# One hybrid encoder step: the five order tables and the PSUM banks drawn anew

### What does this kernel compute?

```python
# layer 0: sliding-window attention and a gated delta rule, gated, one output projection
z = rms_norm(h, norm_g) @ w_in
a_q, a_k, a_v, a_g, b_qkv, b_g, b_beta, b_alpha = split_cols(z, AB_WIDTHS)
q = rms_norm(a_q, q_norm); k = rms_norm(a_k, k_norm)
o_a = swa_prompt(q, k, v, sinks) * jax.nn.silu(a_g)          # or swa_sample
c, new_hist = causal_conv(b_qkv, conv_hist, conv_w)          # 4 taps, SiLU
o_b, s_new = gated_delta_rule(bq, bk, bv, beta, g, s0, chunk)
o_b = rms_norm(o_b, o_norm) * jax.nn.silu(b_g)
y = h + jnp.concatenate([o_a, o_b], axis=-1) @ w_out
# layer 1: pooled stream
z = rms_norm(h, norm_g) @ w_in
u, gate = z[..., :C_WIDTH], z[..., C_WIDTH:]
pooled = trailing_means(u, (2, 4, 8, 16)) - u                # four channel groups
mixed = einsum('btgc,gcd->btgd', pooled, w_grp) * scale
y = h + (mixed * jax.nn.silu(gate)) @ w_out
```

### What does the change do?

The words of the five tables are put in another order and the banks are assigned anew. The same pieces are there, 802 on TensorE, 691 on ScalarE, 675 on VectorE, 231 on GpSimd and 191 on SyncE, and no function is touched. On TensorE 659 pieces stand at another place, by at most 25 places, and 663 write other banks. On ScalarE 564 move (at most 35 places), on VectorE 508 (at most 17), on GpSimd 169 and on SyncE 157. The diff, cut to the heads of the tables and the end of TensorE's:

```diff
 ORDER_PE = """
-NB.1:1 NB.2:5 PC.1.0.0:7 PC.1.0.1:6 PC.1.0.2:1 PC.1.0.3:4 NB.0:7 PC.0.0.0:6 PC.1.1.0:3 PC.1.1.1:0 PC.1.1.2:1 PC.1.1.3:4 PC.0.1.0:7
-PC.1.2.0:6 PC.1.2.1:5 PC.1.2.2:4 PC.1.2.3:1 PC.0.2.0:3 PQ.0:2 DT.0.0:3 PK.0:7 PQ.1:6 PK.1:3 PQ.2:0 PK.2:1 AT.0:5 MX:2 MY:2 AS.0.0.0:6
+NB.1:1 NB.2:6 PC.1.0.0:3 NB.0:0 PC.1.0.1:7 PC.1.0.2:4 PC.1.0.3:6 PC.0.0.0:2 PC.1.1.0:1 PC.1.1.1:5 PC.1.1.2:0 PC.1.1.3:2 PC.0.1.0:6
+PC.1.2.0:5 PQ.0:0 PC.1.2.1:2 PC.1.2.2:3 PC.1.2.3:6 DT.0.0:7 PK.0:4 PC.0.2.0:2 PQ.1:7 PQ.2:6 PK.1:3 MX:1 PK.2:5 AT.0:2 MY:1 AS.0.0.0:2
...
-EP.14.1:1 EP.15.0:4 EP.15.1:2 EM.14.1:7 EG.15.0:5 E2.16:7 EO.14.0:0 EU.16.0:6 EO.14.1:0 EU.16.1:4 EG.15.1:7 EM.15.0:1 EM.15.1:2 EG.16.0:3
-EP.16.0:5 EG.16.1:0 EM.16.0:1 EP.16.1:6 EO.15.0:7 EO.15.1:3 EM.16.1:4 EO.16.0:0 EO.16.1:7
+EP.14.1:7 EM.14.0:3 EU.16.0:5 EP.15.0:6 EM.14.1:4 EU.16.1:3 EM.15.0:0 EP.15.1:4 EO.14.0:5 EO.14.1:3 EG.15.1:5 EP.16.0:0 EP.16.1:1
+EM.15.1:2 EG.16.0:7 EM.16.0:6 EG.16.1:0 EO.15.0:4 EO.15.1:7 EM.16.1:4 EO.16.0:2 EO.16.1:3
 """
 ORDER_ACT = """
-NA.1 NA.2 NB.1 NB.2 NA.0 NB.0 CA.1.0.0 CA.1.0.1 CA.1.0.2 CA.1.0.3 CB.1.0.0 PC.0.0.0 CA.0.0.0 CB.1.0.1 CA.0.0.1 CB.0.0.0 CA.0.0.2 CA.0.0.3
+NA.1 NB.1 NA.2 NB.2 NA.0 NB.0 CA.1.0.0 CA.1.0.1 CA.1.0.2 CB.1.0.0 CA.1.0.3 PC.0.0.0 CB.1.0.1 CA.0.0.0 CA.0.0.1 CA.0.0.2 CA.0.0.3 CB.0.0.0
...
 ORDER_DVE = """
-NB.1 NB.2 TP.1.0.0.0 TP.1.0.0.1 TP.1.0.0.2 NB.0 TP.1.0.1.0 TP.1.0.1.1 TP.1.0.1.2 TP.0.0.0.0 TP.0.0.0.1 TP.0.0.0.2 TP.0.0.1.0 TP.0.0.1.1
+NB.1 NB.2 NB.0 TP.1.0.0.0 TP.1.0.0.1 TP.1.0.0.2 TP.1.0.1.0 TP.1.0.1.1 TP.1.0.1.2 TP.0.0.0.0 TP.0.0.0.1 TP.0.0.0.2 TP.0.0.1.0 TP.0.0.1.1
...
 ORDER_POOL = """
-LD.7 LD.13 LD.0 LD.1 LD.2 LD.3 NA.1 NA.2 NA.0 LD.4 LD.5 HO.0.0 CB.1.0.0 CB.1.0.1 CB.0.0.0 LD.6 HO.0.1 CB.0.0.1 ...
+LD.7 LD.13 LD.2 NA.1 LD.0 LD.1 LD.3 NA.2 NA.0 LD.5 CB.1.0.0 HO.0.0 LD.4 CB.1.0.1 CB.0.0.0 LD.6 CB.0.0.1 CB.1.1.0 HO.0.1 CB.1.1.1 CB.0.1.0
...
 ORDER_SP = """
-LI.1 LI.3 LI.2 LI.9 LI.0 LI.4 LI.10 NA.1 LI.6 LI.7 LI.11 LI.8 LI.12 LI.5 NA.2 NA.3 NA.5 NA.4 SW.2 MX SW.3 CB.2.0.3 ...
+LI.9 LI.3 LI.1 LI.2 LI.0 LI.4 LI.10 NA.1 LI.6 LI.7 LI.11 LI.12 NA.2 LI.5 LI.8 SW.2 NA.3 MX NA.4 SW.3 SW.4 AC.0 SW.5 PK.0 NA.5 CB.2.1.3
...
```

More of the change, by code:

```diff
@@ new lines @@
+PC.1.2.0:5 PQ.0:0 PC.1.2.1:2 PC.1.2.2:3 PC.1.2.3:6 DT.0.0:7 PK.0:4 PC.0.2.0:2 PQ.1:7 PQ.2:6 PK.1:3 MX:1 PK.2:5 AT.0:2 MY:1 AS.0.0.0:2
+NB.3:3 AS.0.0.1:1 AS.0.0.2:0 AS.0.0.3:7 NB.4:2 AS.0.0.4:6 AS.0.1.0:0 AS.0.1.1:4 AT.1:5 AV.0.0:6 DY2.0:2 AS.0.1.2:7 AS.0.1.3:1 G.0.0:6
+DK.0.0:72 DG.0.0:0 AS.0.1.4:1 G.0.1:6 PC.2.0.0:3 AV.0.1:2 DV.0:4 AS.1.0.0:0 L1.0:7 G.1.0:1 AS.1.1.0:2 LR.0.2:5 AC.0:7 AT.2:4 PC.2.0.1:0
+PQ.3:2 PK.3:6 AV.1.0:4 PC.2.0.2:7 PC.2.0.3:4 PC.2.1.0:3 PQ.4:0 LX.0.2:54 LR.0.4:1 AV.1.1:7 DT.1.0:2 PC.2.1.1:6 LX.0.4:74 LR.0.8:5
@@ new lines @@
+AS.2.0.0:7 LX.0.8:55 PK.4:1 DW.0.0:4 DT.1.1:6 PC.2.1.2:7 AS.2.0.1:3 PC.2.1.3:5 G.2.0:3 G.1.1:2 AV.2.0:6 AS.2.1.0:0 SW.0:75 AS.2.1.1:6
+PC.2.2.0:1 SW.1: DY2.1:6 PC.2.2.1:0 DG.1.0:6 SW.2: DG.1.1:6 DV.1:2 AT.3:6 AV.2.1:3 SW.3: DK.1.0:45 G.2.1:1 DK.1.1:52 AS.3.0.0:0 NB.5:6
+PC.2.2.2:7 AS.3.0.1:3 SK.0:6 PC.2.2.3:5 L1.1:0 AT.4:6 AS.3.1.0:4 AS.3.1.1:3 LR.1.2:0 SO:4 AV.3.0:0 AC.1:2 SK.1:6 PQ.5:5 NB.6:7 PK.5:1
+LX.1.2:34 SK.2:7 LR.1.4:6 PQ.6:3 LX.1.4:46 PC.3.0.0:2 LR.1.8:7 AS.4.0.0:1 SK.3:0 PC.3.0.1:5 PC.3.0.2:6 LX.1.8:41 PC.3.0.3:0 LR.1.16:4
@@ new lines @@
+AS.4.0.1:2 LX.1.16:47 PC.3.1.0:1 PC.3.1.1:2 AC.2:6 LR.1.32:7 G.3.0:4 LX.1.32:56 AV.3.1:0 PK.6:7 PC.3.1.2:5 LC1.1:1 PC.3.1.3:2 LC2.1:0
+G.4.0:4 DT.2.0:0 DW.1.0:2 AC.3:1 AV.4.0:5 DW.1.1:3 PC.3.2.0:6 PC.3.2.1:0 DT.2.1:1 G.3.1:2 AS.4.1.0:7 AS.4.1.1:4 SA.1.0:50 SB.1.0:17 AT.5:6
+G.4.1:2 NB.7:3 DY2.2:0 NB.8:7 DG.2.0:4 DG.2.1:5 AV.4.1:3 PC.3.2.2:0 PC.3.2.3:6 AS.5.0.0:7 DK.2.0:13 AS.5.0.1:1 AS.5.1.0:4 PC.4.0.0:7
+DK.2.1:41 SA.1.1:50 AV.5.0:6 AS.5.1.1:3 AT.6:4 L1.2:5 SB.1.1:21 PC.4.0.1:0 PQ.7:2 AS.6.0.0:5 PK.7:4 AS.6.0.1:1 LR.2.2:5 G.5.0:3 LX.2.2:61
@@ new lines @@
+AS.6.1.0:5 DV.2:7 LR.2.4:6 PC.4.0.2:0 AS.6.1.1:3 PC.4.0.3:7 LX.2.4:16 AV.5.1:2 OC.0.0:5 PC.4.1.0:4 PC.4.1.1:6 LR.2.8:3 AT.7:0 PC.4.1.2:1
+PC.4.1.3:7 G.6.0:3 AC.4:4 PC.4.2.0:6 LX.2.8:25 PQ.8:4 LR.2.16:2 PK.8:0 PC.4.2.1:3 LX.2.16:52 PC.4.2.2:1 AS.7.0.0:5 LR.2.32:7 G.5.1:2
+LX.2.32:53 AV.6.0:6 PC.4.2.3:7 LC1.2:0 G.6.1:5 NB.9:0 LC2.2:1 AS.7.0.1:7 NB.10:6 DW.2.0:4 DW.2.1:2 AV.6.1:3 AC.5:1 DT.3.0:0 G.7.0:7
+PC.5.0.0:2 PC.5.0.1:5 OC.1.0:0 AC.6:4 DT.3.1:6 SA.2.0:31 PC.5.0.2:7 PC.5.0.3:6 AS.7.1.0:5 AS.7.1.1:3 PQ.9:0 PK.9:1 AV.7.0:4 SB.2.0:25
@@ new lines @@
+AT.8:3 PC.5.1.0:7 PC.5.1.1:6 G.8.0:5 PC.5.1.2:4 AS.8.0.0:2 AS.8.0.1:0 O.0.0:3 DY2.3:7 PC.5.1.3:2 AS.8.1.0:1 DG.3.0:6 DG.3.1:7 G.7.1:3
+DK.3.0:14 AV.7.1:7 PQ.10:2 DK.3.1:56 DV.3:4 SA.2.1:17 AT.9:5 L1.3:6 AS.8.1.1:3 PC.5.2.0:0 LR.3.2:1 PC.5.2.1:6 AV.8.0:4 SB.2.1:75 LX.3.2:13
+LR.3.4:1 AS.9.0.0:7 NB.11:3 AS.9.0.1:4 LX.3.4:51 G.8.1:7 AS.9.1.0:5 AC.7:4 LR.3.8:0 NB.12:6 PC.5.2.2:4 AV.8.1:3 PC.5.2.3:1 AS.9.1.1:0
+LX.3.8:53 PK.10:7 LR.3.16:6 G.9.0:0 LX.3.16:36 PC.6.0.0:5 LR.3.32:3 PC.6.0.1:4 AC.8:6 LX.3.32:31 PC.6.0.2:2 PC.6.0.3:7 LC1.3:0 PQ.11:6
@@ new lines @@
+AV.9.0:3 LC2.3:0 PC.6.1.0:4 DW.3.0:1 DT.4.0:7 AV.9.1:2 DW.3.1:0 DT.4.1:3 PC.6.1.1:5 PK.11:2 AT.10:7 G.10.0:1 G.9.1:3 PC.6.1.2:7 PC.6.1.3:4
+AS.10.0.0:1 NB.13:5 AC.9:1 G.10.1:3 AS.10.0.1:0 AS.10.1.0:7 PC.6.2.0:2 NB.14:1 AV.10.0:6 AS.10.1.1:5 DY2.4:4 PC.6.2.1:0 PQ.12:7 AT.11:6
+PC.6.2.2:5 PC.6.2.3:1 DG.4.0:4 PK.12:6 AV.10.1:3 PC.7.0.0:4 G.11.0:3 AS.11.0.0:0 DG.4.1:2 AS.11.0.1:5 PC.7.0.1:1 PQ.13:2 AS.11.1.0:0
+AS.11.1.1:6 AT.12:5 DK.4.0:03 PK.13:4 DK.4.1:07 AC.10:1 PC.7.0.2:3 AS.12.0.0:6 AV.11.0:0 AS.12.0.1:5 L1.4:1 PC.7.0.3:7 PQ.14:6 LR.4.2:0
@@ new lines @@
+O.0.1:1 AS.12.1.0:3 PC.7.1.0:0 LX.4.2:71 AS.12.1.1:5 AV.11.1:3 LR.4.4:7 PC.7.1.1:4 PC.7.1.2:3 LX.4.4:25 PK.14:7 DV.4:1 PC.7.1.3:2 AC.11:0
+LR.4.8:4 PC.7.2.0:5 LX.4.8:14 G.12.0:0 AV.12.0:1 PC.7.2.1:3 PC.7.2.2:2 PC.7.2.3:4 G.11.1:1 AT.13:3 G.12.1:5 NB.15:0 AS.13.0.0:2 NB.16:3
+AS.13.0.1:4 AV.12.1:2 AS.13.1.0:4 AS.13.1.1:0 PC.8.0.0:3 PC.8.0.1:4 LR.4.16:7 AT.14:1 AV.13.0:6 O.1.0:0 LX.4.16:72 PC.8.0.2:1 PC.8.0.3:5
+OC.1.1:3 PQ.15:7 SA.3.0:26 PK.15:4 AC.12:2 LR.4.32:3 O.1.1:0 PQ.16:1 SB.3.0:05 PC.8.1.0:2 AS.14.0.0:6 PC.8.1.1:3 OC.2.0:5 PK.16:0 O.2.0:4
@@ new lines @@
+AS.14.0.1:7 G.13.0:5 PC.8.1.2:6 AV.13.1:1 PC.8.1.3:2 G.14.0:7 PC.8.2.0:0 PC.8.2.1:3 SA.3.1:45 LX.4.32:21 G.13.1:6 AC.13:2 AS.14.1.0:7
+AV.14.0:1 AS.14.1.1:5 PC.8.2.2:0 AT.15:4 SB.3.1:37 G.14.1:1 LC1.4:5 AS.15.0.0:4 PC.8.2.3:2 AS.15.0.1:7 G.15.0:5 LC2.4:7 O.2.1:4 AV.14.1:3
+AS.15.1.0:0 DW.4.0:7 AS.15.1.1:6 DT.5.0:2 AC.14:3 DT.5.1:5 OC.2.1:6 DW.4.1:0 O.3.0:4 AV.15.0:1 SA.4.0:03 O.3.1:6 AT.16:3 G.16.0:7
+SB.4.0:02 G.15.1:3 AV.15.1:4 AS.16.0.0:0 AS.16.0.1:1 O.4.0:6 OC.3.0:4 DY2.5:1 DG.5.0:5 DG.5.1:2 O.4.1:7 DK.5.0:05 AS.16.1.0:6 G.16.1:1
@@ new lines @@
+DK.5.1:20 O.5.0:4 O.5.1:0 L1.5:5 E2.0:2 DV.5:7 AS.16.1.1:1 LR.5.2:3 SA.4.1:46 EU.0.0:2 LX.5.2:10 E2.1:6 EG.0.0:5 LR.5.4:6 EU.0.1:2
+OC.3.1:0 EG.0.1:6 LX.5.4:05 SB.4.1:31 EP.0.0:7 LR.5.8:0 EU.1.0:4 LX.5.8:07 EP.0.1:5 E2.2:3 LR.5.16:1 O.6.0:2 LX.5.16:07 AV.16.0:4
+AV.16.1:5 EG.1.0:3 LR.5.32:2 EM.0.0:7 EM.0.1:4 LX.5.32:65 EU.1.1:1 LC1.5:0 EG.1.1:6 LC2.5:3 EO.0.0:4 DT.6.0:7 DW.5.0:2 DW.5.1:1 EU.2.0:5
+DT.6.1:4 SA.5.0:63 EP.1.0:7 AC.15:2 OC.4.0:1 EO.0.1:0 EG.2.0:6 SB.5.0:27 EU.2.1:1 EP.1.1:4 DY2.6:2 EG.2.1:5 DG.6.0:0 EM.1.0:7 EM.1.1:3
@@ new lines @@
+O.6.1:4 DG.6.1:6 O.7.0:3 DK.6.0:41 DK.6.1:07 O.7.1:2 EO.1.0:6 L1.6:1 OC.4.1:2 EP.2.0:0 EO.1.1:3 EP.2.1:7 E2.3:1 SA.5.1:04 LR.6.2:3 O.8.0:7
+EM.2.0:0 AC.16:2 EU.3.0:4 SB.5.1:65 EG.3.0:1 EM.2.1:3 O.8.1:7 LX.6.2:50 EG.3.1:6 LR.6.4:0 EO.2.0:5 LX.6.4:02 EO.2.1:3 E2.4:4 EP.3.0:1
+LR.6.8:0 EU.3.1:6 LX.6.8:50 EU.4.0:3 EM.3.0:1 LR.6.16:7 EP.3.1:2 EU.4.1:4 LX.6.16:52 DV.6:7 EM.3.1:6 EP.4.0:3 LR.6.32:2 EG.4.0:0 EO.3.0:1
+LX.6.32:62 EO.3.1:7 LC1.6:5 DT.7.0:6 EM.4.0:0 OC.5.0:5 LC2.6:3 E2.5:2 EP.4.1:4 EG.4.1:7 DW.6.0:2 DW.6.1:5 EU.5.0:1 DT.7.1:2 EU.5.1:3
@@ new lines @@
+EG.5.0:6 SA.6.0:52 O.9.0:4 EM.4.1:1 OC.5.1:2 O.9.1:0 O.10.0:2 DY2.7:5 DG.7.0:4 O.10.1:0 EP.5.0:2 SB.6.0:75 E2.6:1 DG.7.1:2 EP.5.1:0
+EG.5.1:4 DK.7.0:63 EO.4.0:2 DK.7.1:75 EO.4.1:1 SA.6.1:57 L1.7:3 EM.5.0:6 EU.6.0:0 SB.6.1:15 LR.7.2:2 EG.6.0:7 LX.7.2:02 EG.6.1:4 EM.5.1:6
+EP.6.0:2 OC.6.0:1 LR.7.4:3 EU.6.1:0 EO.5.0:7 DV.7:6 LX.7.4:13 O.11.0:4 LR.7.8:1 EO.5.1:2 EP.6.1:5 LX.7.8:71 E2.7:0 EM.6.0:6 LR.7.16:4
+O.11.1:7 LX.7.16:25 EU.7.0:0 LR.7.32:5 EU.7.1:4 LX.7.32:65 EM.6.1:7 EG.7.0:1 LC1.7:4 EG.7.1:6 LC2.7:3 EO.6.0:4 DW.7.0:3 DW.7.1:2 E2.8:7
@@ new lines @@
+EO.6.1:1 EP.7.0:3 DT.8.0:5 OC.6.1:0 DT.8.1:6 EU.8.0:4 EP.7.1:1 EG.8.0:5 EM.7.0:6 EM.7.1:0 SA.7.0:12 O.12.0:3 EP.8.0:0 EO.7.0:4 SB.7.0:73
+EO.7.1:0 EU.8.1:6 EM.8.0:2 O.12.1:3 EP.8.1:7 E2.9:6 DY2.8:0 EG.8.1:2 EM.8.1:4 DG.8.0:7 EU.9.0:0 DK.8.0:16 DG.8.1:3 EG.9.0:0 DK.8.1:57
+EP.9.0:6 EO.8.0:2 L1.8:1 EO.8.1:7 SA.7.1:50 LR.8.2:1 EU.9.1:4 E2.10:6 SB.7.1:52 EM.9.0:4 LX.8.2:17 EP.9.1:3 EU.10.0:0 LR.8.4:1 EG.9.1:4
+LX.8.4:62 OC.7.0:1 DV.8:3 EU.10.1:7 O.13.0:5 LR.8.8:1 EG.10.0:4 EM.9.1:1 LX.8.8:65 O.13.1:3 E2.11:1 LR.8.16:0 EO.9.0:6 EG.10.1:2
@@ new lines @@
```

(40 more changed lines are left out.)

186 lines of the change are left out of this document (58 added, 128 removed).

### What does the profiler show before the change?

How to read it: one execution, slowest core, us unless ns; L and a number is a source line. 1 busy time by engine, 2 the same in 40 slices (tenths; PEclk the granted TensorE clock), 3 DMA queues, 4 the chain that set the end, 5 groups by cost and what they waited for, 6 DMA issues and landing times.

```text
span 711.2 us, 20872 instructions; the slowest of 8 cores (707.3 to 711.2 us)
## 1 busy us (share of the span) xinstructions
PE 653.7 (92%) x8363; PEld 483.6 (68%) x8363; DVE 530.8 (75%) x1260; ACT 480.3 (68%) x946; POOL 337.5 (47%) x396
## 2 busy tenths in 40 slices
...
GB/s 170 175 214 147 2 90 78 115 157 114 149 161 45 5 168 115 16 147 72 151 155 267 151 194 190 100 181 72 120 139 120 120 135 76 180 88 119 105 22 86
DMA packets 37823, 87.32 MB, mean 123 GB/s; under 512 B 7243, under 2 KB 12631, under 8 KB 36062
## 3 DMA queue, kind: packets, MB, share of 16 engines
...
...
## 4 chain that ended last, share of the span: by engine, by line
PE 71%; DVE 9%; ACT 6%; POOL 6%; issue 4%; DMA 4%; SPq 1%; DVEq 0%; POOLq 0%; ACTq 0%
PE psb L649 20%; PE psb L644 13%; PE psb L1009 8%; PE psb L671 8%; DVE t_EA L1395 2%; PE psb L1074 2%; PE psb L873 2%; PE psb L806 1%; PE psb L730 1%; PE psb L745 1%; DVE t_EA L1392 1%; POOL t_thp L1748 1%; PE psb L878 1%; PE psb L1052 1%; DMA t_EA<-xp 1%
## 5 line engine op out<-in xcount | busy, mean ns | idle before, releaser
L1395 DVE SCALAR_TENSOR_TENSOR t_EA<-psb,t_par,t_EA 128x256 f32<-128x256 f32 x288 | 119.7, 475 | 9.6 <-ACT t_EA L1147 9.2
L671 PE MATMUL psb<-t_EA,t_Wab 128*128 128x259 bf16 x768 | 102.3, 282 | 10.8 <-DVE t_EA L1395 7.3
L671 PEld LDWEIGHTS psb<-t_EA,t_Wab 128*128 128x128 bf16 x768 | 73.5, 101 | 27.4 <-DVE t_EA L1395 7.8
L1748 POOL TENSOR_TENSOR t_thp<-t_thp,t_EA 128x512 f32<-128x512 f32 (+1 forms) x54 | 63.6, 1178 | 49.8 <-ACT t_thp L1154 46.7
L649 PE MATMUL psb<-t_Wab,t_EA 128*128 128x512 bf16 (+2 forms) x392 | 78.8, 346 | 3.0 <-ACT t_kG L1209 0.9
L644 PE MATMUL psb<-t_xb,t_Wab 128*128 128x128 bf16 (+1 forms) x1088 | 64.7, 218 | 0.8 <-DVE t_DT L1658 0.8
L649 PE MATMUL psb<-t_Wab,t_xb 128*128 128x512 bf16 (+1 forms) x272 | 64.0, 379 | 0.0
L644 PE MATMUL psb<-t_EA,t_Wab 128*128 128x128 bf16 x1024 | 62.9, 219 | 0.3 <-ACT t_EA L1195 0.3
L1769 POOL TENSOR_SCALAR t_rst<-t_st 128x1 f32<-128x1 f32 (+1 forms) x17 | 3.8, 221 | 124.7 <-ACT t_EA L1315 65.2
L644 PEld LDWEIGHTS psb<-t_xb,t_Wab 128*128 128x128 bf16 x1088 | 60.1, 98 | 2.3 <-DVE t_DT L1658 1.3
L644 PEld LDWEIGHTS psb<-t_EA,t_Wab 128*128 128x128 bf16 x1024 | 59.0, 97 | 1.7 <-ACT t_EA L1195 0.8
...
## 6 DMA issues: line engine op xcount, KB each, us to landing
...
```

Of the source, the lines that this page charges most:

```text
L671: i = on.at(e.matmul(bank[b][:, 0:259], lhsT=WC(c)[:, j, k, :], rhs=XT[u % 2][:, k, :], start=(k == 0), stop=(k == 7)))
L1395: on.at(e.scalar_tensor_tensor(out=yv[k % 4], in0=bank[bk][:, r:r + 256], scalar=w, in1=yv[k % 4], op0=ALU.mult, op1=ALU.add)).then_inc(dv ...
L1748: on.at(e.tensor_tensor(out=pair_of(thp[:], W), in0=pair_of(thp[:], W), in1=pair_of(yv2(k), W), op=ALU.mult)).then_inc(pool_silu)
```

### What were the times without the change?

| | before |
|---|---|
| time, median of 3 (lowest to highest) | 711.58 us (711.53 to 713.12) |
| the profiled execution's own time | 712.73 us |
| span of its slowest core (all cores) | 711.2 us (707.3 to 711.2) |
| TensorE matmul busy | 653.7 us, 92% |
| VectorE / ScalarE / GpSimd busy | 530.8 / 480.3 / 337.5 us |
| granted TensorE clock, mean of each core | 0.975 to 0.981 |
| DMA | 87.32 MB |

### What did the forecast say?

TensorE was taken to bound the kernel, busy for 653.7 of 711.2 us. The only nonzero term, a 2.7 us gain at the opening, came off 711.6 us to give 708.9 us, with a range of 702.5 to 715.0 us.

### Faster or slower?

The edit cost 1.3% of the run time.

The new tables and banks make the kernel slower: 721.58 us against 711.74 us, medians of six runs each, a ratio of 1.0132 with a 95% interval from 1.0108 to 1.0156. That is 9.8 us, and the forecast range ended at 715.0 us. In some executions four of the eight cores run at a lower granted clock; the ratios here leave these out, the medians do not.

A forecast was written before the change was run, and what follows sets the result against it.

The forecast's parts named there:

- about 57 us of idle time: Whole kernel: all that another order can win is TensorE's idle time, about 57 us, most of it at the two ends.
- the row load behind two others: At the start: tile 1 is normalised before tile 2 is squared, but the row load issues third; even, within 1 us.
- a fuller opening: TensorE's new head draws tile 0's transpose and the first q projection forward; gain a quarter of 10.8 us, 2.7 us.
- the first wait, 12.3 us: At the start: TensorE waits 12.3 us for the first normalised tile, behind the first row load of 8.04 us.
- two waits: Waits of order on TensorE: 7.3 us for VectorE's convolution taps and 3.5 us for a normalised query.
- The danger that I had named: At the start: VectorE waits for tile 0 ahead of the first taps; the lost start would cost another 2 us.
- The clock: Between 50 and 100 us: the clock of 0.80 could rise a little with a fuller TensorE; nothing added for it.
- The middle and the end: The long middle, with under 4 us idle between 200 and 650 us, and the last stage: both taken at zero.
- the strongest loss: In the middle: 663 pieces on other banks bring short new waits; half a per cent more idle time costs 2.3 us.
- the stretch from 100 to 200 us: TensorE is busy for 90.7 us there; its 9.3 us of idle time were counted among the 44.6 us.
- The last stage: End of the kernel: taken at zero, though the last 61.2 us hold 9.2 us of TensorE idle time.

### Why was the prediction wrong?

**What bounds the kernel.** I said that TensorE bounds it, that about 57 us of idle time are all that can be won, and that most of it lies at the two ends. That held: TensorE is busy 655.3 us after against 653.7 before, so 7.6 of the 9.2 us in the slowest core's span are new idle time.

**The main cause.** The loss comes from row and weight loads that are issued too late, and to the smaller part, 0.41 of 1.32%, from what else was changed. With only the words of those loads moved, in the tables of GpSimd, ScalarE and SyncE, and every order of TensorE and VectorE and every bank left alone, the kernel before took 1.0121 times its time, where the whole change gives 1.0132; with the same loads made early again the changed kernel came down to 1.0041. Most weight has the load of the rows of tile 7. ScalarE frees the buffer by normalising tile 5, which stands 35 places later in its new table, behind GpSimd's rms for it, which also stands later; and SyncE's word for the load stands behind a state load and two stores, which wait for ScalarE and VectorE. So it was issued at 122.5 us and not at 89.2 us, ScalarE stood 4.6 us for it, VectorE lost 4.6 us from 120 to 140 us, and the granted clock fell to 1.2 GHz for 6.8 us on the slowest core. In the kernel before, the late load costs 1.07% and the first loads 0.14%; there TensorE stood 4.0 us behind it and then ran at 1.2 GHz for 6.8 us on every core. In the changed kernel it is the other way round, 0.56% for the first loads and another 0.35% for tile 7, with intervals that overlap. The traces show why the price moves: over the work from 118 to 163 us the changed kernel fell back by 1.6 us on every core when both the first loads and that of tile 7 were early (here and below: on the six of the eight cores whose matmul records are complete in the trace); with them late it fell back by 2.6 us on a core that kept the full clock, by 4.8 to 5.4 us on four that were at 1.2 GHz for 3.4 us, and by 6.3 us on one that was there for 6.8 us. A good part of a late load's price is the clock.

**The start.** I counted the row load behind two others as even, within 1 us, and put the gain of a fuller opening at 2.7 us. The first of these steps failed. I had taken the first wait, 12.3 us, as one for the first row load, but it was for the rows of tile 2, since ScalarE squared them first. The new ScalarE table does free tile 1 from that: with the first loads in the order of before the first transpose starts 1.1 us earlier than in the kernel before. But the first projection needs both tiles, and tile 2 is now normalised later, so there it starts 0.9 us later; and with the late loads alone, in the kernel before, it starts 1.6 us later. Together it is 2.2 us, from a mean of 15.4 us to one of 17.7 us. Then the c2 weights were issued at 28.6 and not 15.4 us, so that 8.9 us of waiting for them stood where 7.3 us of waiting for the taps had been. I had not read the place of the c2 load at all, though it stands in the head of GpSimd's table in the diff. A gain is there, and its size is near mine: with the first loads as before the changed kernel is 2.6 us ahead at 68 us. That agreement is in part luck, as I had taken a quarter of two waits without a row for it, and there the one for the taps fell only from 7.3 to 6.0 us and the one before the first scores from 3.5 to 3.2 us. The late loads ate the gain; the changed kernel is only 0.3 us ahead at 68 us. The danger that I had named, VectorE waiting for tile 0 ahead of the first taps, was 2.7 us of VectorE's time on core 7, and TensorE's wait for the taps did not grow.

**The clock.** I added nothing for it between 50 and 100 us. It cost on most cores: in their mean TensorE lost 3.5 us to the kernel before between 68 and 95 us. For the work from 66 to 95 us the cores were at 1.2 GHz for 10.4 us before and for 17.0 us after, on average, and TensorE's idle time grew by 1 us. The slowest core doesn't show it, as its clock from 50 to 100 us rose from 0.80 to 0.83; core 1 does. Its windows, before and then after:

```profile
60.00:90.00 30.00, 25.36 (x271) 19.34 (x272) 18.20 (x68) 20.77 (x47) 13.01 (x19) 0.77 0.38 86
```

```profile
60.00:90.00 30.00, 23.98 (x223) 18.07 (x221) 16.68 (x67) 16.77 (x41) 13.72 (x20) 0.60 0.53 113
```

TensorE is busy for nearly as long in both and does 223 matmuls where it did 271.

**The middle and the end.** I took both at zero, and named the middle as the place of the strongest loss, by short waits from new banks, 2.3 us. The step that failed most is a term that the sum doesn't have: the stretch from 100 to 200 us, whose 9.3 us of idle time I had counted, was put at nothing without a reason. There TensorE fell back by another 4.8 us between 118 and 129 us. The loss has another form than I named: one late load, not many short waits. There is a gain too. TensorE waited 2.9 us for VectorE near 170 us before, with 3.4 to 6.8 us at 1.2 GHz behind it on all eight cores; both are gone, and every kernel with the new tables in that whole stretch wins back 3.6 us between 163 and 189 us. Between 401 and 455 us the changed kernel falls back by 2.3 us. There TensorE waits 3.0 us on core 7 for the attention rows of tile 7, whose load SyncE issues at 445.9 us, behind another load that has to wait for a store that took 4.7 us. This is read from the trace; no run isolates it. Nor does one isolate what is left of the loss when the loads are early, 0.41%. The banks were never changed alone. The last stage was rightly taken at zero: TensorE is 7.1 us behind at 455 us and 7.4 us at the end.

**The slowest core.** I summed for one core. The time is that of the slowest of eight, and with the mean of the cores 5.6 to 6.5 us up, another 3 to 4 us come from the greater spread. Where that comes from stays open: with the late loads made early the slowest core stands 3.4 us above the mean in place of 5.7, but with the late loads put into the kernel before it stands 2.2 us above it, no more than in that kernel itself (2.1 us). There the mean of the cores rose by 8.5 us, more than with the whole change. So the same loss, 1.2 and 1.3%, is made up differently, and the new orders and banks seem to bring some time back in the mean and to spread the cores; no run changed them alone.
